# Squares of K summed over channels: one fp32 matmul, or a rounded high part and a low part in fp32r

## The chip, the cores and the metric

One Trainium2 chip, all 8 cores, one launch of the same program on each core with its own tokens and its own sequence. The metric is the time in microseconds of the slowest core; the time of a kernel is the median over its runs.

## The reference, cut to what matters

One inference step of a decoder layer: an S5 state-space branch and a forgetting-attention branch on the same normalised input, merged by gates, then an output projection and an FFN. All in float32. The change touches the norm of K alone:

```
z = rms_norm(x, norm_g) @ w_in
u, q, k, v, f_logit, gate_ssm, gate_att = split(z)
k = rms_norm(k.reshape(b, l, 8 heads, 128), k_g)    # x * rsqrt(mean(x*x) + eps) * g over the 128 channels of a head
```

K after this norm is an output of the kernel, and the attention scores are made from it.

## The kernel before, in words

Each core holds a window of T = 516 tokens (512 of the prompt that end with its own 64, and 4 of its sample sequence). x stands transposed in SBUF, channels on partitions. All large products take weights as units of 128x1024 floats that SyncE loads (`load`, L402 to L408), ScalarE rounds into a high part in fp32r (`hi_to`, L424) and VectorE subtracts into a low part (`lo_to`, L432). TensorE then makes three fp32r products, x high with w high, x low with w high, x high with w low (`product`, L442 to L446, and `window_product`, L456).

The work has two parts. First come 48 window units (steps m = 0 to 47; window tile i = m // 2 has two units): 8 tiles of u, 8 of K (i = 8 to 15), 8 of V, for all 516 tokens in two halves of 258 columns. From step 33 on units of the q product and of the gates stand between window units. Then come the rest of the gates, the attention, the GLU, the branches, the output projection and the FFN for the core's own 68 tokens; with the q units these are 416. The order of all engines is written out by hand: each engine has its own loop over m, and semaphores tie them together. How far ahead ScalarE and VectorE make parts is set by the rings of slots (`ahead`).

Around the change, for head h of K:

- Step m = 2h + 17: VectorE copies the tile out of PSUM, times the token's factor, into k_t (L1743). ScalarE squares it into `stage[h % 2]` (L980). Behind the Square ScalarE waits for the K sum of the head before (s_ks) and takes its square root into k_root (L986). VectorE makes the reciprocal (L1853) and the normed k_t (L1854) of that head before.
- Step m = 2h + 19: TensorE, behind its window unit, multiplies `ones` (128x128) with the squares, in two halves of 258 columns, into banks 6 and 7 (L1319), which sums them over the channels and spreads the sum over all partitions.
- In steps up to 23 TensorE has the sums over blocks of the state-space branch (L1180) behind the window unit, ahead of the K sum; in steps 25 to 32 it has two products with b_t (L1194), whose results ScalarE copies to bu_sb (L964) and GpSimd scales and adds (L780 to L785, six operations a step). When the last is done GpSimd starts its scan over the tokens (L761, L763, L764), in whose course and behind which it gathers the pages of the cache (L793), which the decode scores (L1371) read. At step 33 four units of q stand ahead of the K sum.
- VectorE's first V tile (L1751, L1752) overwrites `stage` and waits for all eight K sums.

The loads from unit U_REST on, into the slots that lie where the window was, wait until TensorE has used the last window unit but one (s_used) and ScalarE has copied the core's own columns out (s_xo). The larger ring after that has ten slots.

Of the kernel before, what the change touches and what calls it, by code (L numbers as in the profile page):

```python
# [16 lines left out]
F32R = mybir.dt.float32r  # L17
I32 = mybir.dt.int32
ALU = mybir.AluOpType
ACT = mybir.ActivationFunctionType  # L20
AX_X = mybir.AxisListType.X

P = 128
# [3 lines left out]
HEADS, D_SSM, D_FF = 8, 1024, 5632  # L27
OWN_P = SEQ // CORES
OWN = OWN_P + DEC_SEQ
T = SEQ + DEC_SEQ  # L30
HT = T // 2
# [72 lines left out]
KU_TILE, KK_TILE, KV_TILE = 0, 8, 16  # L104
# [67 lines left out]
def build(nc, a):  # L172
# [3 lines left out]
    def at(name, shape, dt, off):  # L176
        n = 4
        for d in shape[1:]:
            n *= d
        assert off + n <= limit, (name, off + n - limit)  # L180
        return nc.alloc_sbuf_tensor_at(name, shape, dt, offset=base + off)
# [32 lines left out]
    ones = rest("ones", [P, P])  # L214
# [8 lines left out]
    stage = rest("stage", [P, 2, T])  # L223
# [48 lines left out]
    k_t = at("k_t", [P, HEADS, T], F32, o_a)  # L272
# [3 lines left out]
    o_v1 = o_v + 2 * SLOT  # L276
# [3 lines left out]
    in_v = Area(o_v, o_v1)  # L280
# [11 lines left out]
    w_diag = in_w("w_diag", [P, 2, 2, BLOCKS, 16])  # L292
    w_prod = in_w("w_prod", [P, 2, 2, 2, BLOCKS, 16])
    in_w = Area(o_f, o_rest)
    w_f = at("w_f", [P, KD, F_COLS], F32, o_f)
    lf_t = in_w("lf_t", [HEADS, 5 * P])
    f_pad = in_w("f_pad", [P, 5 * P])
# [87 lines left out]
    ps = nc.alloc_psum_tensor("ps", [P, 8, 512], F32)  # L385
    sem = nc.alloc_semaphore
# [158 lines left out]
    def rest_of(eng, lo, hi, src, done):  # L545
        eng.tensor_tensor(lo, src, hi.bitcast(F32), ALU.subtract).then_inc(done, 1)
# [9 lines left out]
    s_sq, s_acc, s_sum, s_root = (sem(n) for n in (  # L556
        "squares", "squares_added", "squares_summed", "roots_ready"))
# [4 lines left out]
    s_win = sem("window_tile_copied")  # L562
    s_utr, s_un = sem("u_turned"), sem("u_nat_ready")
    s_ksq, s_ks, s_kr, s_kn = sem("k_squares"), sem("k_summed"), sem("k_root_ready"), sem("k_normed")
    s_vtr, s_vn, s_vout = sem("v_turned"), sem("v_nat_ready"), [sem("v_stored0"), sem("v_stored1")]
    s_vnew = sem("v_new_ready")
    s_pw, s_pwe, s_ptr, s_pn = sem("even_powers_ready"), sem("odd_powers_ready"), sem("powers_turned"), sem("powers_nat_ready")
# [36 lines left out]
    with nc.Block() as block:  # L604
# [229 lines left out]
        def _(act):  # L834
# [83 lines left out]
            for m in range(N_WIN * UW):  # L918
                i, s = divmod(m, UW)
                if m == 1:  # L920
                    roots()
                hi_to(act, ahead[u_win(m)])
                if m == 2:

                    act.wait_ge(s_rturn, 1)
                    act.activation(rstd[:, 0:SEQ], ps[:, 6, :], ACT.Copy)
                    act.activation(rstd[:, SEQ:T], ps[:, 7, 0:DEC_SEQ], ACT.Copy).then_inc(s_rspr, 1)
                for kind, n, u in small_behind(m):
                    hi_to(act, ahead[u])
                    if kind == "gate" and n % UD == UD - 1:  # L930
                        early_gate(n // UD, u)
                if m == Q_LAST:

                    act.wait_ge(s_used, PLACE["q", 2 * UD - 1] + 1)
                    act.wait_ge(s_hin, KH)
                    for t in range(2):
                        act.activation(q_nat[:, t * NT:(t + 1) * NT], ps[0:OWN, 4 + t, :], ACT.Copy, scale=r_own[:, 0:1])\
                           .then_inc(s_qev, 1)
                    act.wait_ge(s_qsq, 1)
                    act.activation(q_stat[:, :], q_stat[:, :], ACT.Sqrt, scale=1.0 / P, bias=consts[0:OWN, 0:1])\  # L940
                       .then_inc(s_qrt, 1)
                if m == Q_TURN_STEP:

                    act.wait_ge(s_qtr, 2)
                    for h in range(2):
                        act.activation(q_t[:, 4 * h:4 * h + 4, :], four(4 + h), ACT.Copy, scale=qg_scaled[:, :])\
                           .then_inc(s_qt, 1)
                if 0 <= m - TURN_STEP < W_STEPS:
                    powers(m - TURN_STEP)
                if 0 <= m - TURN_STEP - 1 < W_STEPS:  # L950
                    own_channels(m - TURN_STEP - 1)
                if m == BU_STEP - 1:

                    act.wait_ge(s_uz, 1)
                    for j in range(4):
                        r = slice(32 * j, 32 * j + 32)
                        act.activation(uz[r, :, j, :], u_own[r, :, :], ACT.Copy).then_inc(s_uz, 1)
                t = m - BU_STEP
                if 0 <= t < KH:
                    act.wait_ge(s_bu, t + 1)  # L960
                    if t >= 2:
                        act.wait_ge(s_hin, t - 1)
                    for c in range(2):
                        ins = act.activation(bu_sb[:, t % 2, c, :, :], four(4 + c), ACT.Copy)  # L964
                    ins.then_inc(s_buc, 1)
                if m == XO_STEP:

                    act.wait_ge(s_used, HI_PHASES[0])
                    act.activation(xo_hi[:, :, :], xn_hi[:, :, PAST:T].bitcast(F32), ACT.Copy).then_inc(s_xo, 1)
                    act.activation(xo_lo[:, :, :], xn_lo[:, :, PAST:T].bitcast(F32), ACT.Copy).then_inc(s_xo, 1)  # L970
                if s < UW - 1:
                    continue
                h = i - KK_TILE
                if 0 <= h < HEADS:
                    act.wait_ge(s_win, i + 1)
                    if h >= 2:
                        act.wait_ge(s_ks, h - 1)
                    else:
                        act.wait_ge(s_utr, KH - 1 + h)
                    act.activation(stage[:, h % 2, :], k_t[:, h, :], ACT.Square).then_inc(s_ksq, 1)  # L980
                h = i - 1 - KK_TILE
                if 0 <= h < HEADS:
                    act.wait_ge(s_ks, h + 1)
                    if h:
                        act.wait_ge(s_kn, h)
                    act.activation(two(k_root[:, :]), pair(3), ACT.Sqrt, scale=1.0 / P, bias=eps).then_inc(s_kr, 1)  # L986
                h = i - KV_TILE
                if 0 <= h < HEADS:
                    act.wait_ge(s_win, i + 1)
                    act.dma_start(a["v_out"][:, h, :], stage[:, h % 2, PAST:T]).then_inc(s_vout[h % 2], 16)  # L990
# [138 lines left out]
        def _(pe):  # L1129
# [96 lines left out]
            for m in range(N_WIN * UW):  # L1226
                i, s = divmod(m, UW)
# [16 lines left out]
                if m == 2:  # L1244
# [3 lines left out]
                    for b in range(5):  # L1248
                        at_b = (6, b * P) if b < 4 else (7, 0)
                        cols = min(P, T - b * P)  # L1250
                        mm = pe.matmul(ps[:, at_b[0], at_b[1]:at_b[1] + cols], f_root[:, 0, b:b + 1].broadcast_to([P, P]),
                                       ident[:, 0:cols], start=True, stop=True)
# [8 lines left out]
                if m == Q_TURN_STEP:  # L1261
                    pe.wait_ge(s_qn, 1)
                    for h in range(HEADS):
                        mm = pe.transpose(ps[:, 4 + h // 4, (h % 4) * OWN:(h % 4 + 1) * OWN],
                                          q_nat[:, h * P:(h + 1) * P], ident[0:OWN, 0:OWN])
# [9 lines left out]
                if s == 0 and 0 <= t < KH:  # L1275
# [8 lines left out]
                    for b in range(BLOCKS):  # L1284
                        mm = pe.transpose(ps[0:PB, 6 + t % 2, b * P:(b + 1) * P], stage[:, t % 2, b * PB:(b + 1) * PB],
                                          ident[:, :])
# [17 lines left out]
                if m == LF_STEP:  # L1304
                    pe.wait_ge(s_lf, 1)
                    for b in range(5):
                        mm = pe.transpose(ps[0:HEADS, 4 + b // 4, (b % 4) * P:(b % 4 + 1) * P],
                                          lf_w[:, 0, b * HEADS:(b + 1) * HEADS], ident[:, :])
                    mm.then_inc(s_lftr, 1)
                h = i - 1 - KK_TILE  # L1310
                if 0 <= h < HEADS:

                    pe.wait_ge(s_ksq, h + 1)
                    if h:
                        pe.wait_ge(s_kr, h)
                    else:
                        pe.wait_ge(s_un, KH)
                    for half in range(2):
                        mm = pe.matmul(ps[:, 6 + half, 0:HT], ones[:, :], stage[:, h % 2, half * HT:(half + 1) * HT],  # L1319
                                       start=True, stop=True)  # L1320
                    mm.then_inc(s_ks, 1)
                h = i - 1 - KV_TILE
                if 0 <= h < HEADS:
# [75 lines left out]
            for k in range(N_GATES * UD - G_EARLY):  # L1399
# [9 lines left out]
                if k == 3:  # L1409

                    pe.wait_ge(s_gate, G_EARLY // UD)
                    for h in range(HEADS):
                        mm = pe.transpose(ps[0:DEC_SEQ, 4 + h // 4, (h % 4) * P:(h % 4 + 1) * P], v_s[:, h, :],
                                          ident[:, :])
# [42 lines left out]
            for n in range(N_GLU * UH):  # L1457
# [11 lines left out]
                if 0 <= b < DEC_GROUPS:  # L1469
# [7 lines left out]
                    for p in range(4):  # L1477
                        mm = pe.transpose(ps[:, 2 + b % 2, p * P:(p + 1) * P],
                                          scores[:, (4 * b + p) * P:(4 * b + p + 1) * P], ident[:, :])
# [108 lines left out]
        def _(eng):  # L1588
# [177 lines left out]
            for m in range(N_WIN * UW):  # L1766
                i, s = divmod(m, UW)
# [58 lines left out]
                if m == CQ_STEP:  # L1826
                    eng.wait_ge(s_cq, 1)
                    eng.tensor_copy(c_row[:, :].unsqueeze(2), ps[:, 5, 0:HEADS + 2].rearrange("p (r e) -> p r e", e=2)
                                    [:, :, 0:1]).then_inc(s_cqc, 1)
                t = i - 2 - KU_TILE  # L1830
                if s == 0 and 0 <= t < KH:
                    eng.wait_ge(s_utr, t + 1)
# [324 lines left out]
```

## Time and profile before

| | us |
|---|---|
| runs of the kernel before | 1075.12 (median), 1074.69, 1081.45 |
| the profiled execution, its time | 1077.21 |
| its span on the slowest core (core 3) | 1075.4 |
| spans of the cores 0 to 7 | 1065.4, 1073.7, 1072.1, 1075.4, 1074.7, 1069.5, 1066.9, 1075.3 |
| TensorE busy, weight loads, VectorE, ScalarE, GpSimd | 1017.6, 692.8, 775.0, 607.6, 312.4 |

The span goes from the first to the last instruction; the execution's own time is 1.8 us longer. PE is TensorE's matmuls, PEld its weight loads, DVE is VectorE, ACT ScalarE, POOL GpSimd, SP SyncE (SPq its queue of DMAs). A name with brackets behind a row, as [3.40 <-DMA w_raw], is the time for which the engine was idle ahead of it, and what it had waited for.

### The profile page before, as it was taken

The page shows a single profiled execution, that of the slowest core. Times are in us where ns is not written, and L with a number is a line of the kernel's source. Part 1 is how long each engine was busy: PE and PEld are TensorE (multiplying, and loading weights), DVE is VectorE, ACT ScalarE, POOL GpSimd, SP SyncE. Part 2 cuts the span into 40 slices and gives each one's busy share as a digit, 9 for nine tenths or more (in the row PEclk, how much of TensorE's full clock was granted, in tenths as well). Part 3 has the DMA queues.
Part 4 walks back from the last instruction along what each step waited for, and adds up shares of the span by engine and source line. Part 5 has one row for each costly group of instructions (what it writes and reads, how often), then busy time and mean ns, then how long its engine had stood idle before and what let it go on. Part 6 is the DMA issues. An engine that isn't in the chain of part 4 may idle for free.

```text
span 1075.4 us, 15992 instructions; the slowest of 8 cores (1065.4 to 1075.4 us)
## 1 busy us (share of the span) xinstructions
PE 1017.6 (95%) x6202; PEld 692.8 (64%) x6202; DVE 775.0 (72%) x988; ACT 607.6 (57%) x741; POOL 312.4 (29%) x509
## 2 busy tenths in 40 slices
PE   5999999999999999799888998999999999999998
PEld 4899999899788886455544554544444544454444
DVE  5966778555675547657666988887787878887776
ACT  5423343323443537555755777776676666766665
POOL 2684440455998888512130000000000000000000
PEclk9999999999999999999899999999999999999999
DMA  9432140323665669999999999999999999999996
GB/s 281 135 93 68 60 138 21 89 62 105 214 211 180 190 206 277 279 322 333 319 317 316 337 329 338 325 326 336 323 343 323 329 335 325 343 325 339 326 327 222
DMA packets 75451, 270.63 MB, mean 252 GB/s; under 512 B 10140, under 2 KB 10308, under 8 KB 74540
## 3 DMA queue, kind: packets, MB, share of 16 engines
q1 hardware_dynamic: 68976, 251.12, 72.4%
q0 software_dynamic: 5248, 18.22, 5.2%
q8 instruction: 49, 0.80, 0.3%
q10 hardware_dynamic: 1152, 0.28, 0.1%
q14 instruction: 26, 0.21, 0.1%
HBM read 268.40 MB, written 1.18 MB: 251 GB/s over the span
## 4 chain that ended last, share of the span: by engine, by line
PE 34%; DMA 33%; POOL 15%; DVE 8%; ACT 4%; issue 4%; SPq 0%; POOLq 0%; ACTq 0%; DVEq 0%
PE ps L456 16%; DMA w_raw<-w_up 15%; DMA w_raw<-w_down 10%; DVE w_lo L432 5%; PE ps L446 5%; POOL h_prod L761 5%; POOL hs L764 4%; POOL h_t L763 4%; PE ps L442 4%; PE ps L443 3%; ACT w_hi L424 3%; DMA w_raw<-w_out 2%; DMA w_raw<-w_gate 2%; DMA page<-cache_v,idx 2%; DMA x_raw<-x_t 1%
## 5 line engine op out<-in xcount | busy, mean ns | idle before, releaser
L432 DVE TENSOR_TENSOR w_lo<-w_raw,w_hi 128x1024 fp32r<-128x1024 f32 x464 | 568.7, 1235 | 258.5 <-ACT w_hi L424 250.2
L424 ACT ACTIVATE w_hi<-w_raw 128x1024 fp32r<-128x1024 f32 x464 | 489.1, 1059 | 422.5 <-PE ps L456 122.4
L456 PE MATMUL ps<-xn_hi,w_hi 128*128 128x258 f32 x768 | 160.7, 291 | 0.0
L456 PE MATMUL ps<-xn_lo,w_hi 128*128 128x258 f32 x768 | 156.4, 285 | 0.1
L442 PE MATMUL ps<-w_hi,x_hi 128*68 128x512 f32 x352 | 140.2, 398 | 4.1 <-ACT w_hi L424 3.5
L443 PE MATMUL ps<-w_hi,x_lo 128*68 128x512 f32 x352 | 138.4, 393 | 0.0
L456 PEld LDWEIGHTS ps<-xn_hi,w_hi 128*128 128x128 f32 x768 | 120.8, 191 | 3.6 <-issue 1.6
L446 PE MATMUL ps<-w_lo,x_hi 128*68 128x512 f32 x352 | 115.6, 410 | 5.4 <-DVE w_lo L432 0.8
L456 PEld LDWEIGHTS ps<-xn_lo,w_hi 128*128 128x128 f32 x768 | 119.8, 191 | 0.9 <-DVE xn_lo L1655 0.5
L456 PE MATMUL ps<-xn_hi,w_lo 128*128 128x258 f32 x768 | 102.1, 286 | 0.0
L456 PEld LDWEIGHTS ps<-xn_hi,w_lo 128*128 128x128 f32 x768 | 97.6, 192 | 0.8 <-issue 0.8
L446 PEld LDWEIGHTS ps<-w_lo,x_hi 128*68 128x68 f32 x352 | 39.9, 138 | 64.3 <-DVE w_lo L432 55.0
L442 PEld LDWEIGHTS ps<-w_hi,x_hi 128*68 128x68 f32 x352 | 48.5, 138 | 48.5 <-ACT w_hi L424 17.6
L442 PE MATMUL ps<-w_hi,h_hi 128*68 128x512 f32 x176 | 69.8, 397 | 1.9 <-ACT w_hi L424 1.7
L443 PE MATMUL ps<-w_hi,h_lo 128*68 128x512 f32 x176 | 69.2, 393 | 0.0
L443 PEld LDWEIGHTS ps<-w_hi,x_lo 128*68 128x68 f32 x352 | 48.6, 138 | 26.9
L446 PE MATMUL ps<-w_lo,h_hi 128*68 128x512 f32 x176 | 57.9, 410 | 3.1 <-DVE w_lo L432 0.2
L761 POOL TENSOR_TENSOR h_prod<-hs,coef 128x128 f32<-128x128 f32 x66 | 49.3, 747 | 5.1
L764 POOL TENSOR_TENSOR hs<-h_t,hs 128x64 f32<-128x64 f32 x68 | 45.7, 673 | 5.3
L763 POOL TENSOR_TENSOR h_t<-h_prod 128x64 f32<-128x64 f32 x68 | 41.7, 613 | 5.3
L446 PEld LDWEIGHTS ps<-w_lo,h_hi 128*68 128x68 f32 x176 | 19.6, 138 | 33.7 <-DVE w_lo L432 29.7
L442 PEld LDWEIGHTS ps<-w_hi,h_hi 128*68 128x68 f32 x176 | 24.2, 138 | 25.4 <-ACT w_hi L424 9.9
(387 smaller groups left out, 1264.6 us busy)
## 6 DMA issues: line engine op xcount, KB each, us to landing
w_raw<-w_up SPq DMA_DIRECT2D x176, 512.0 KB, 12.6
w_raw<-w_down SPq DMA_DIRECT2D x88, 512.0 KB, 12.6
w_raw<-w_gate SPq DMA_DIRECT2D x64, 512.0 KB, 6.7
w_raw<-w_kvu SPq DMA_DIRECT2D x48, 512.0 KB, 5.7
w_raw<-w_out SPq DMA_DIRECT2D x32, 512.0 KB, 9.8
w_raw<-w_q SPq DMA_DIRECT2D x16, 512.0 KB, 5.8
w_raw<-w_br_ssm SPq DMA_DIRECT2D x16, 512.0 KB, 10.0
w_raw<-w_br_att SPq DMA_DIRECT2D x16, 512.0 KB, 5.9
```

Of the source, the lines that this page charges most:

```text
L424: act.activation(w_hi[hi_slot[n]][:, :], w_raw[s][:, :], ACT.Copy).then_inc(s_hi, 1)
L432: eng.tensor_tensor(w_lo[s][:, :], w_raw[s][:, :], w_hi[hi_slot[n]][:, :].bitcast(F32), ALU.subtract)\
L442: pe.matmul(out, hi(KU * j + kt), whi[:, cols], start=j == 0 and kt == 0, stop=False)
L443: pe.matmul(out, lo(KU * j + kt), whi[:, cols], start=False, stop=False)
L446: mm = pe.matmul(out, hi(KU * j + kt), wlo[:, kt * NT:(kt + 1) * NT], start=False, stop=j == units - 1 and kt == KU - 1)
L456: mm = pe.matmul(ps[:, bank + half, 0:HT], w[:, kt * P:(kt + 1) * P], x[:, s * KW + kt, half * HT:(half + 1) * HT], start=first, stop=last ...
L761: step(pool, pool.tensor_tensor(h_prod[:, :, :, :], x.unsqueeze(1).broadcast_to([P, 2, 2, STILES]), coef[:, :, :, :], ALU.mult))
L763: step(pool, pool.tensor_tensor(h_t[:, :, :], h_prod[:, :, 0, :], h_prod[:, :, 1, :], ALU.add))
L764: step(pool, pool.tensor_tensor(hs[:, :, :, t], h_t[:, :, :], hs[:, :, :, t], ALU.add))
```

## The change

The squares are written once as before, into `stage`, and once more as fp32r into k_sq. VectorE subtracts the second from the first into k_sq_lo, in the step between (m = 2h + 18), behind its w_lo of that step. The K sum is made of four fp32r matmuls with `ones_r`, a copy of `ones` in fp32r, in place of two in fp32. The Square waits for the subtraction of two heads before, in place of the K sum of two heads before, and for the K sum of the head before. The new tiles lie in an area that held the small tables of the discretisation.

```diff
@@ -292,6 +292,10 @@
     w_diag = in_w("w_diag", [P, 2, 2, BLOCKS, 16])
     w_prod = in_w("w_prod", [P, 2, 2, 2, BLOCKS, 16])
     in_w = Area(o_f, o_rest)
+    k_sq = at("k_sq", [P, T], F32R, in_v.o)
+    k_sq_lo = at("k_sq_lo", [P, T], F32R, in_v.o + T * 4 + 16)
+    ones_r = at("ones_r", [P, P], F32R, in_v.o + 2 * T * 4 + 32)
+    assert in_v.o + (2 * T + P) * 4 + 32 <= o_v1
     w_f = at("w_f", [P, KD, F_COLS], F32, o_f)
     lf_t = in_w("lf_t", [HEADS, 5 * P])
     f_pad = in_w("f_pad", [P, 5 * P])
@@ -562,6 +566,7 @@
     s_win = sem("window_tile_copied")
     s_utr, s_un = sem("u_turned"), sem("u_nat_ready")
     s_ksq, s_ks, s_kr, s_kn = sem("k_squares"), sem("k_summed"), sem("k_root_ready"), sem("k_normed")
+    s_klo = sem("k_squares_low_parts")
     s_vtr, s_vn, s_vout = sem("v_turned"), sem("v_nat_ready"), [sem("v_stored0"), sem("v_stored1")]
     s_vnew = sem("v_new_ready")
     s_pw, s_pwe, s_ptr, s_pn = sem("even_powers_ready"), sem("odd_powers_ready"), sem("powers_turned"), sem("powers_nat_ready")
@@ -974,10 +979,16 @@
                 if 0 <= h < HEADS:
                     act.wait_ge(s_win, i + 1)
                     if h >= 2:
-                        act.wait_ge(s_ks, h - 1)
+                        act.wait_ge(s_klo, h - 1)
                     else:
                         act.wait_ge(s_utr, KH - 1 + h)
+                    if h:
+                        act.wait_ge(s_ks, h)
+                    else:
+                        act.wait_ge(s_root, 2)
+                        act.activation(ones_r[:, :], ones[:, :], ACT.Copy)
                     act.activation(stage[:, h % 2, :], k_t[:, h, :], ACT.Square).then_inc(s_ksq, 1)
+                    act.activation(k_sq[:, :], k_t[:, h, :], ACT.Square).then_inc(s_ksq, 1)
                 h = i - 1 - KK_TILE
                 if 0 <= h < HEADS:
                     act.wait_ge(s_ks, h + 1)
@@ -1310,14 +1321,16 @@
                 h = i - 1 - KK_TILE
                 if 0 <= h < HEADS:

-                    pe.wait_ge(s_ksq, h + 1)
+                    pe.wait_ge(s_ksq, 2 * h + 2)
+                    pe.wait_ge(s_klo, h + 1)
                     if h:
                         pe.wait_ge(s_kr, h)
                     else:
                         pe.wait_ge(s_un, KH)
                     for half in range(2):
-                        mm = pe.matmul(ps[:, 6 + half, 0:HT], ones[:, :], stage[:, h % 2, half * HT:(half + 1) * HT],
-                                       start=True, stop=True)
+                        for x in (k_sq, k_sq_lo):
+                            mm = pe.matmul(ps[:, 6 + half, 0:HT], ones_r[:, :], x[:, half * HT:(half + 1) * HT],
+                                           start=x is k_sq, stop=x is k_sq_lo)
                     mm.then_inc(s_ks, 1)
                 h = i - 1 - KV_TILE
                 if 0 <= h < HEADS:
@@ -1827,6 +1840,10 @@
                     eng.wait_ge(s_cq, 1)
                     eng.tensor_copy(c_row[:, :].unsqueeze(2), ps[:, 5, 0:HEADS + 2].rearrange("p (r e) -> p r e", e=2)
                                     [:, :, 0:1]).then_inc(s_cqc, 1)
+                h = i - 1 - KK_TILE
+                if s == 0 and 0 <= h < HEADS:
+                    eng.wait_ge(s_ksq, 2 * h + 2)
+                    rest_of(eng, k_sq_lo[:, :], k_sq[:, :], stage[:, h % 2, :], s_klo)
                 t = i - 2 - KU_TILE
                 if s == 0 and 0 <= t < KH:
                     eng.wait_ge(s_utr, t + 1)
```

`rest_of(eng, lo, hi, src, done)` (L546) is `eng.tensor_tensor(lo, src, hi.bitcast(F32), ALU.subtract).then_inc(done, 1)`.

## Rows read from the trace of the kernel before

**Rows 1.** The page: TensorE's and others' busy time; the DMA share in 40 slices
```profile
PE 1017.6 (95%) x6202; PEld 692.8 (64%) x6202; DVE 775.0 (72%) x988; ACT 607.6 (57%) x741; POOL 312.4 (29%) x509
...
DMA  9432140323665669999999999999999999999996
```

**Rows 2.** Windows: length, busy PE, PEld, DVE, ACT, POOL, granted clock, DMA share, GB/s
```profile
150.00:290.00 140.00, 136.60 (x1037) 129.56 (x1036) 88.76 (x124) 54.37 (x101) 69.35 (x107) 1.00 0.32 96
290.00:410.00 120.00, 119.82 (x823) 101.62 (x822) 69.63 (x72) 52.51 (x54) 107.30 (x163) 1.00 0.64 198
...
415.00:420.00 5.00, 5.00 (x30) 3.29 (x30) 5.00 (x5) 3.41 (x4) 4.35 (x5) 1.00 0.98 288
...
440.00:1065.00 625.00, 590.12 (x2989) 310.58 (x2989) 479.33 (x467) 419.21 (x446) 30.67 (x32) 0.99 1.00 326
```

**Rows 3.** Chain of waits in the K stretch: start us, us, what
```profile
181.53 0.93 PE ps L1319 x4
...
226.11 0.92 PE ps L1194 x4
227.03 0.87 PE ps L1319 x4
...
234.63 5.81 PE ps L456 x48
...
241.35 0.87 PE ps L1319 x4
...
262.38 3.92 DMA w_raw<-w_q
```

**Rows 4.** Records of the K sum (ns min/median/max), and the page's group of a window product
```profile
L1319 PE MATMUL ps<-stage,ones x32: 378/381/437, 166.2 to 275.1; 128*128 128x258 f32 x32
...
L456 PE MATMUL ps<-xn_hi,w_hi 128*128 128x258 f32 x768 | 160.7, 291 | 0.0
```

**Rows 5.** Timeline of VectorE and ScalarE in steps 27 and 28: start us, us
```profile
230.85 1.23 DVE L432 TENSOR_TENSOR w_lo<-w_raw,w_hi 128x1024 fp32r<-128x1024 f32 x1 [5.61 <-ACT w_hi L424]
...
232.00 0.69 DVE L1743 TENSOR_TENSOR k_t<-ps,rstd 128x516 f32<-128x516 f32 x1
...
232.72 0.64 ACT L980 ACTIVATE stage<-k_t 128x516 f32<-128x516 f32 x1 [1.32 <-DVE k_t L1743]
...
233.26 0.67 ACT L986 ACTIVATE k_root<-ps,consts 128x516 f32<-128x516 f32 x1
...
237.33 1.06 ACT L424 ACTIVATE w_hi<-w_raw 128x1024 fp32r<-128x1024 f32 x1 [3.40 <-DMA w_raw<-w_kvu]
237.38 0.76 DVE L1854 SCALAR_TENSOR_TENSOR k_t<-k_t,vecs,k_root 128x516 f32<-128x516 f32 x1
...
238.42 1.23 DVE L432 TENSOR_TENSOR w_lo<-w_raw,w_hi 128x1024 fp32r<-128x1024 f32 x1 [0.29 <-ACT w_hi L424]
```

**Rows 6.** Timeline of GpSimd beside VectorE, step 28 and from 275 us
```profile
239.04 1.11 POOL L780 TENSOR_TENSOR hs<-bu_sb,f_fac 128x272 f32<-128x272 f32 x1 [3.10 <-ACT bu_sb L964]
240.11 0.63 POOL L781 TENSOR_TENSOR hs<-bu_sb,f_fac 128x272 f32<-128x272 f32 x1
...
242.02 0.78 POOL L784 TENSOR_TENSOR hs<-hs,bu_im 128x272 f32<-128x272 f32 x1
...
275.13 0.32 POOL L763 TENSOR_TENSOR h_t<-h_prod 128x64 f32<-128x64 f32 x1
...
276.32 5.29 DVE L432 TENSOR_TENSOR w_lo<-w_raw,w_hi 128x1024 fp32r<-128x1024 f32 x4
...
276.57 1.19 POOL L763 TENSOR_TENSOR h_t<-h_prod 128x64 f32<-128x64 f32 x1
```

**Rows 7.** Who waited for whom, late stretches: us in total, times, longest us
```profile
PEld ps L1371 <- DMA page<-cache_k,idx: 3.3, 1, 3.3
...
ACT w_hi L424 <- DMA w_raw<-w_up: 66.5, 127, 2.5
...
SPq L408 <- PE ps L456: 196.7, 27, 37.5
```

## The prediction

> **What bounds the kernel now.** I read first the busy shares and the row of DMA tenths [rows 1]. TensorE is busy 95% of the span, and the DMA engines show 9 in nearly every slice from the middle on. An average over such different stages says little, so the windows by stretch come next [rows 2]. From 150 to 290 us, where K is made, TensorE is busy 136.6 of 140.0 us and the DMA share is only 0.32; from 290 to 410 us it is busy 119.8 of 120.0 us at a DMA share of 0.64. At 415 us the share jumps to 0.98 and stays at 1.00 until 1065 us. So the kernel has two halves. Up to about 412 us each step costs what TensorE's queue holds. After that the weights come as fast as the DMA engines bring them, and ScalarE waits for w_up again and again (127 waits) [rows 7]. The second half begins when TensorE gets there: the loads of the larger ring wait for the last window units, so a first half that is shorter by x moves the whole second half forward by x. SyncE's loads wait for TensorE in the first half, too [rows 7].
>
> The chain of waits says the same for the K stretch: it is TensorE all the way, one window unit (48 matmuls, 5.81 us), then the small products behind it, then the K sum, L1319, then the next unit, without a gap [rows 3]. The K sum is thus on the path with its whole length.
>
> **What is removed and added on TensorE.** The K sum is made 8 times (h = 0 to 7, steps m = 19, 21, ... 33), each time two fp32 matmuls of 258 columns. The trace has 32 records for these 16 matmuls, so each fp32 matmul runs as two records [rows 4]. In the chain the four records take 0.93 us where they follow the sums of the blocks (m = 19, 21, 23) and 0.87 us where they follow the b_t products (m = 25 to 31) [rows 3]; for m = 33 I take 0.87 too. In all 3 x 0.93 + 5 x 0.87 = 7.14 us.
>
> In their place stand four fp32r matmuls of 128 partitions by 258 columns, high and low for each half. That is exactly the shape of the window products: L456 has one record per matmul (the group of 768 is 48 units x 8 tiles x 2 halves) [rows 4], and 48 of them take 5.81 us [rows 3], so 0.121 us each and 0.48 us for four. The weights are reloaded with each matmul there as here. The number of records stays at 32; only each becomes shorter. The loss when TensorE goes from fp32 to fp32r falls once in each such step before and after. Saved: 3 x (0.93 - 0.48) + 5 x (0.87 - 0.48) = 1.35 + 1.95 = 3.30 us. The bounds: the new sum can't cost less than 0.48 by any row here, and if a product with a fresh start cost as much as an fp32 record now, the saving is 0.
>
> Records and rule can be compared here. Rows 4 show two records for an fp32 matmul and one for fp32r. The Trainium skill, "FP8 and Floating Point Precision", section "TensorE Precision Notes", says that true FP32 takes four passes through the array; if an fp32r product is one, 8 passes a head become 4 and the K sums fall to half of 7.14 us. By that rule the saving would be 3.6 us instead of 3.3; the rows of L456 are nearer, so they decide.
>
> **What is added on ScalarE.** Eight more Squares of 128x516, 0.64 us each, the second starting 0.55 us after the first by the pitch of the two rows [rows 5], and once a Copy of ones, smaller than a Square. The Square is also moved behind the wait for the K sum of the head before. That wait was already there, directly behind the Square, for the Sqrt, and the sum was then long over: in the step at 232 us the Square waits for k_t, made at 232.0 to 232.7, while the K sum before it had begun at 227.03 and lasted 0.87 [rows 3, 5]. So the reordering costs nothing, and the Sqrt comes 0.55 us later. Behind it ScalarE's next w_hi waits 3.40 us for its load anyway [rows 5]; that idle time hides 0.55 us and, at h = 0, the Copy. The new wait for the roots (only at h = 0) is for something done over 100 us earlier.
>
> **What is added on VectorE.** Eight subtractions of 128x516, k_sq_lo. The rows show 1.23 us for the same operation with 1024 columns and 0.69 for a product of 516 columns [rows 5]; half of the first is 0.62, so between 0.62 and 0.69, I take 0.69. VectorE has time: it is busy 88.8 of 140 us there [rows 2]. The question is whether the low part is ready when TensorE comes to it, since that wait would hold up TensorE's queue, with the next window unit behind it.
>
> The tightest case is the head whose sum stands at 241.35 us [rows 3, 5]. In the old trace VectorE ends k_t at 238.14 (237.38 + 0.76) and starts w_lo at 238.42. With the Sqrt 0.55 us later the reciprocal and k_t are 0.55 later as well, so w_lo starts at about 238.6 to 238.7, the subtraction stands behind it at about 239.8 and ends at 240.5. TensorE comes to the K sum at 241.35 - 0.39 = 240.96, as one K sum lies between (227.03). Margin 0.5 us. By the same working the head after it has about the same; the ones before have 1 us and more, as no such VectorE queue is behind them or its load comes later, and at m = 33 four q units stand before the sum. One thing eats into the margin. GpSimd works just then: its L780 took 1.11 us, L781 0.63 [rows 6], and VectorE can lose the time of one such operation. Four w_lo beside GpSimd's scan took 5.29 us, 1.32 each, where the operation behind a single w_lo starts 1.15 us after it [rows 5], so one short operation of GpSimd costs 0.1 to 0.2 us [rows 6]. A long one of 0.63 would bring the low part to 241.1, some 0.1 to 0.2 us too late. I put 0.1 us in all for that, with 0 and 2 x 0.3 as ends.
>
> **Sum.** 3.30 - 0.10 = 3.2 us less on TensorE by the end of m = 33. Nothing of this stretch is given back before 412 us, as TensorE is full to then, and the DMA-paced half starts 3.2 us earlier. The profiled execution took 1077.2 us (span 1075.4); by the sum it would be 1074.0 and its span 1072.2. The median of the runs shown is 2.1 us below that execution, 1075.12, so the forecast for it is 1075.1 - 3.2 = 1071.9 us.
>
> **Rivals.**
> 1. *The DMA half swallows it.* If the stream of weights after 415 us were limited by something that doesn't move with TensorE, the 3.2 us become waiting there: 1075.1 us. For it: 650 us at a DMA share of 1.00 [rows 2]. Against it: before 412 us the share is 0.64, so the stream isn't ahead of TensorE, and the loads wait for TensorE [rows 7].
> 2. *GpSimd's scan sets the path.* The chain leaves TensorE at 262.4 us for the last w_q load, ScalarE's bu_sb and GpSimd, whose scan stands ahead of most page gathers in its queue [rows 3], and TensorE waits 3.3 us for a page behind it [rows 7]. The scan starts after seven of the eight K sums: 3 x 0.45 + 4 x 0.39 = 2.9 us earlier; the last subtraction on VectorE lies beside its first operations and can hold one up by 0.6. Then 2.3 us are gained: 1072.8 us. Against it: while TensorE waits there the weights go on landing at a share of 1.00, so the wait shouldn't move the end.
> 3. *Slower: the low part comes late.* If GpSimd, once it has the port that it shares with VectorE, kept it for all six operations of a step (L784 begins at 242.02 and takes 0.78, as does the last, so until about 243.5 us) [rows 6], the subtraction would end at 244.2 and TensorE would wait 3.2 us. That can happen to three heads (at 227, 241 and 256 us; at 212 GpSimd has nothing yet, at 274 the four q units cover it): 9.7 us lost against 3.3, so 1075.1 + 6.4 = 1081.5 us. It decides from a wait of 3.3 / 3 = 1.1 us per head. For it: GpSimd's h_t beside w_lo takes 1.19 us, where it is 0.32 alone [rows 6], so the two do exclude each other. Against it: in the four w_lo in a row VectorE gets its turn after each single operation of GpSimd [rows 6]. The Trainium skill, "SBUF — State Buffer", section "SBUF: two separate sides", calls this an exclusive lock, held for a whole instruction, which a VectorE operation with two SBUF inputs needs against a reading GpSimd; so each such wait is for one instruction, not for six, and the rows agree.
> 4. *The change doesn't do what it says*, and the fp32r products run as two records each like the old ones: eight records of 0.22 us per head in place of four, 7.1 us more: 1082.2 us. Against it: one record per matmul at L456 [rows 4].
>
> **Chances.** Forecast 0.66; rival 1: 0.14; rival 2: 0.12; rival 3: 0.05; rival 4: 0.03. The range holds the forecast, rival 2 and rival 1. Its upper end is rival 1 with 0.5 us for scatter (two of the three runs before lie 0.4 apart), 1075.6. Its lower end is the forecast less 1.7 us, by which the spans of cores 1 and 3, both among the slow ones, differ (1073.7 and 1075.4), as which core is slowest can change: 1070.2. About 1% is what a measurement of this kernel can tell from no change, here 10.8 us; no case above reaches it on either side. Faster by over 1%: 0.01, within: 0.97, slower: 0.02.
>
> **What would show it.** In the changed profile the line of the K sum should have 32 records of about 0.28 us, their four in the chain 0.48 us or little more; the step from one window unit to the next with a K sum 7.2 us instead of 7.6 in the b_t steps. The Squares are 16, VectorE has 8 subtractions of about 0.69 us, and TensorE waits for them no more than 0.3 us at any head. The DMA share should reach 0.98 about 3 us earlier, and the span end earlier by the same. I am wrong if TensorE's idle time before the K sums exceeds 1 us in all (rival 3), if the four records take 0.8 us or more (rival 4), or if the jump of the DMA share comes earlier and the end doesn't (rival 1).

## The result, and the profile after

The changed kernel takes 1078.3 us (median of 22 runs) where the kernel before takes 1075.0. The ratio is 1.0024, with an interval of 1.0016 to 1.0032, so it is 2.6 us slower (1.7 to 3.4). Forecast was 3.2 us less. By more than 1% nothing moved. (The medians count all runs while the ratios, by which differences are given here, leave out those in which a die ran longer at a lower granted clock, and as two of the four chips used gave one or both dies a granted clock near 0.9, where the kernel before took 1088 and 1090 us, their runs are given only as ratios to the kernel before on the same chip or by the undisturbed die.)

What TensorE does for the sums came out nearly as forecast. These are the records of the new K sum on core 3, high parts and low parts, then the subtraction (ns min/median/max):

```profile
L1332 PE MATMUL ps<-k_sq,ones_r x16: 281/366/595, 164.9 to 279.2; 128*128 128x258 f32 x16
...
L1332 PE MATMUL ps<-k_sq_lo,ones_r x16: 279/283/419, 165.1 to 279.3; 128*128 128x258 f32 x16
...
L550 DVE TENSOR_TENSOR k_sq_lo<-stage,k_sq x8: 695/942/1135, 160.9 to 273.1; 128x516 fp32r<-128x516 f32 x8
```

32 records again. Those of the low parts take 0.28 us where the records were 0.38 before [rows 4]; of the high parts the first of each sum is longer (0.37 us at 201 us, 0.48 at 232 us), so their median is 0.37. Records overlap, and what a sum costs TensorE is read from the chain. The subtraction takes 0.69 to 0.75 us in the first four heads and 1.13 or 1.14 in the last four, where GpSimd works beside it; the median of 0.94 lies between the two groups. The chain of waits of the same core (start us, us, what) shows both the gain and the loss:

```profile
178.96 0.84 PE ps L1191 x8
179.80 3.96 issue
183.77 1.20 PE ps L1332 x4
184.97 8.05 PE ps L460 x48
...
201.00 0.54 PE ps L1332 x4
...
216.20 1.20 PE ps L1205 x4
217.40 0.86 PE ps L1332 x4
218.26 6.89 PE ps L460 x48
...
232.79 0.48 PE ps L1332 x4
```

At 201 and 233 us four records take 0.54 and 0.48 us, where they took 0.93 and 0.87 [rows 3]; forecast was 0.48 for each. At 179.80, in step 21 (h = 1), TensorE stands for 3.96 us ahead of its K sum. Then the sum takes 1.20 us, and the window unit behind it 8.05 us in place of 5.8. The page calls the wait "issue", as it had no releaser to name; VectorE's timeline shows it:

```profile
176.00 3.38 DVE L1870 RECIPROCAL k_root<-k_root 128x516 f32<-128x516 f32 x1
179.41 0.76 DVE L1871 SCALAR_TENSOR_TENSOR k_t<-k_t,vecs,k_root 128x516 f32<-128x516 f32 x1
180.09 1.22 DVE L436 TENSOR_TENSOR w_lo<-w_raw,w_hi 128x1024 fp32r<-128x1024 f32 x1
...
182.08 0.74 DVE L1732 TENSOR_REDUCE w_sum<-w_prod 128x16 f32<-128x256 f32 x2
182.97 0.69 DVE L550 TENSOR_TENSOR k_sq_lo<-stage,k_sq 128x516 fp32r<-128x516 f32 x1
```

The low part ends at 183.66, and TensorE goes on at 183.77. The squares of this head had been ready since 168 us (ScalarE's second Square starts at 167.39 and takes 0.62), two steps ahead of the sum. VectorE was busy all the time with what stands ahead in its queue: the powers of step 19 (build_powers), the scan of past_lf, the reciprocal of the head before, w_lo, and the products with b_state. The windows of this core (length, busy PE, PEld, DVE, ACT, POOL, granted clock, DMA share, GB/s) show the second half of the loss:

```profile
180.00:185.00 5.00, 1.23 (x6) 1.26 (x7) 4.82 (x10) 1.45 (x6) 0.00 (x0) 0.81 0.00 0
185.00:190.00 5.00, 5.00 (x25) 5.00 (x25) 4.54 (x7) 1.85 (x3) 0.00 (x0) 0.51 0.01 3
190.00:195.00 5.00, 5.00 (x44) 5.00 (x44) 2.28 (x3) 1.88 (x5) 0.00 (x0) 1.00 0.00 0
...
217.00:222.00 5.00, 5.00 (x30) 4.96 (x29) 1.83 (x2) 2.63 (x5) 2.37 (x4) 0.66 0.03 10
```

Behind the stand TensorE's granted clock is 0.51, which is the lower of its levels, 1.2 GHz, and 25 records fit where 44 do at 1.00. So on core 3 step 21 costs 3.96 + (1.20 - 0.54) + (8.05 - 5.81) = 6.9 us, against a gain of 3 x (0.93 - 0.54) + 5 x (0.87 - 0.48) = 3.1 for the eight sums: 3.8 us more. Core 3 is the extreme case. The wait is the same on all eight cores (3.96 or 3.97 us), but the unit behind it takes 6.60 to 7.08 us on the other seven, where the step costs 5.4 to 5.7 us, so 2.3 to 2.5 more than is gained. The runs say 2.6.

At 217 us the clock is low once more, behind a wait of 2.9 us for uz. That place waited before, too. In the changed kernel the clock fell there on cores 0, 3, 5 and 7, among them the three slowest; in the kernel before on cores 4 and 7. Core 0 has both places in its chain:

```profile
181.04 3.97 issue
185.01 1.20 PE ps L1332 x4
186.21 6.60 PE ps L460 x48
...
216.75 2.18 PE ps L1205 x4
218.94 0.86 PE ps L1332 x4
219.80 6.85 PE ps L460 x48
```

Without the fall these last three take 1.18, 0.48 and 5.8 us (cores 1, 2, 4 and 6), so it costs core 0 2.4 us more. Each kernel has one trace, and how much of this second loss is the change's isn't shown.

On the slowest core, core 0, the windows by stretch are the counterpart of [rows 2]:

```profile
150.00:290.00 140.00, 132.37 (x1009) 126.98 (x1008) 90.52 (x128) 56.70 (x108) 66.84 (x100) 0.96 0.27 86
290.00:410.00 120.00, 119.18 (x815) 100.73 (x813) 72.51 (x74) 50.10 (x51) 107.30 (x163) 1.00 0.58 196
...
440.00:1065.00 625.00, 588.81 (x3013) 314.48 (x3012) 481.41 (x470) 419.48 (x447) 37.72 (x36) 0.99 1.00 328
```

Core 0's TensorE has 7.6 us of idle time in the K stretch, where core 3 of the kernel before had 3.4, and a granted clock of 0.96 there. The other two stretches are as they were.

### The profile page after: what moved, and what is told of

It is laid out like the page before. It is cut to its first block, busy times and chain, and to the rows that moved or that the text cites. A ratio compares the mean times of both kernels' runs of the same rounds, so it can differ in the third digit from the quotient of the medians.

```text
span 1076.4 us, 16009 instructions; the slowest of 8 cores (1066.0 to 1076.4 us)
## 1 busy us (share of the span) xinstructions
PE 1012.5 (94%) x6202; PEld 695.4 (65%) x6202; DVE 782.4 (73%) x996; ACT 611.3 (57%) x750; POOL 317.4 (29%) x509
## 3 DMA queue, kind: packets, MB, share of 16 engines
HBM read 268.40 MB, written 1.18 MB: 250 GB/s over the span
## 4 chain that ended last, share of the span: by engine, by line
PE 40%; DMA 28%; POOL 15%; DVE 8%; ACT 5%; issue 4%; SPq 0%; POOLq 0%; ACTq 0%; DVEq 0%
PE ps L460 16%; DMA w_raw<-w_up 13%; DMA w_raw<-w_down 8%; PE ps L450 7%; PE ps L446 5%; DVE w_lo L436 5%; PE ps L447 5%; POOL h_prod L766 5%; POOL hs L769 4%; POOL h_t L768 4%; ACT w_hi L428 3%; DMA page<-cache_v,idx 2%; DMA x_raw<-x_t 1%; PE ps L1191 1%; DMA page<-cache_k,idx 1%
## 5 line engine op out<-in xcount | busy, mean ns | idle before, releaser
L460 PEld LDWEIGHTS ps<-xn_lo,w_hi 128*128 128x128 f32 x768 | 122.2, 194 | 0.0
L766 POOL TENSOR_TENSOR h_prod<-hs,coef 128x128 f32<-128x128 f32 x66 | 51.6, 782 | 5.1
```

The costliest lines, as they stand in the source:

```text
L460: mm = pe.matmul(ps[:, bank + half, 0:HT], w[:, kt * P:(kt + 1) * P], x[:, s * KW + kt, half * HT:(half + 1) * HT], start=first, stop=last ...
L766: step(pool, pool.tensor_tensor(h_prod[:, :, :, :], x.unsqueeze(1).broadcast_to([P, 2, 2, STILES]), coef[:, :, :, :], ALU.mult))
```

## The experiments

Theory A: the late low part at h = 1 and the clock's fall behind it. Rival B: the added work of ScalarE and VectorE, or the root that comes later, wherever they stand. Rival C: the saving doesn't reach the end.

**The low part made early.** The edit, in VectorE's loop:

```diff
-                h = i - 1 - KK_TILE
-                if s == 0 and 0 <= h < HEADS:
-                    eng.wait_ge(s_ksq, 2 * h + 2)
-                    rest_of(eng, k_sq_lo[:, :], k_sq[:, :], stage[:, h % 2, :], s_klo)
...
+                h = i - KK_TILE
+                if s == UW - 1 and 0 <= h < HEADS:
+                    eng.wait_ge(s_ksq, 2 * h + 2)
+                    rest_of(eng, k_sq_lo[:, :], k_sq[:, :], stage[:, h % 2, :], s_klo)
                 w = (m - TURN_STEP) // 2 + 1
                 if (m - TURN_STEP) % BATCH == 0 and 1 <= w < STILES // BATCH:
```

> Edit: the kernel after the change, but VectorE makes the low part in the step of its Square (m = 2h + 17), behind times_b and ahead of build_powers and the reciprocal, in place of the step after. Theory A (the change is slower because TensorE waited 4 us at step 21 for the low part, which stood in VectorE's queue behind build_powers, the scan, the reciprocal and w_lo, and because its granted clock fell behind that wait): the wait and the fall at 185 to 190 us are gone, the K sums take 0.48 to 0.53 us, step 21's unit 5.8 us, and the time is 3 us below the kernel before (1072 against 1075). Rival B (what costs is the added work of ScalarE and VectorE and the later root, wherever they stand): it stays at the kernel before or above, 1075 to 1078.

Measured: 1072.0 us against 1075.35, ratio 0.9972 (0.9961 to 0.9982), 3.0 us faster, within 0.2 us of the forecast for the change. At the first b_t product the clock fell on none of the eight cores. Chain of this kernel, core 3:

```profile
179.67 0.54 PE ps L1332 x4
180.21 5.81 PE ps L460 x48
...
208.51 0.48 PE ps L1332 x4
208.99 5.81 PE ps L460 x48
```

VectorE makes the low part at once behind the products with b_state, ahead of the powers:

```profile
167.46 0.74 DVE L1732 TENSOR_REDUCE w_sum<-w_prod 128x16 f32<-128x256 f32 x2
168.35 0.70 DVE L550 TENSOR_TENSOR k_sq_lo<-stage,k_sq 128x516 fp32r<-128x516 f32 x1
169.00 0.06 DVE L510 MEMSET pw<- 128x4 f32 x1
```

All the work of the change is still there, and so is the later root. Rival B falls.

**High part only.** TensorE adds the high part twice; there is no subtraction and no wait for one, and ScalarE's Square waits for the K sum of two heads before in its place (K's sum of squares is then another number).

```diff
-                    pe.wait_ge(s_klo, h + 1)
...
-                        for x in (k_sq, k_sq_lo):
-                            mm = pe.matmul(ps[:, 6 + half, 0:HT], ones_r[:, :], x[:, half * HT:(half + 1) * HT],
-                                           start=x is k_sq, stop=x is k_sq_lo)
+                        for part in range(2):
+                            mm = pe.matmul(ps[:, 6 + half, 0:HT], ones_r[:, :], k_sq[:, half * HT:(half + 1) * HT],
+                                           start=part == 0, stop=part == 1)
```

> Edit: the kernel after the change without the low part: TensorE adds the fp32r high part twice (so the sum of squares is of other numbers, four matmuls as before), VectorE subtracts nothing and TensorE waits for nothing of it; the two Squares on ScalarE stay. Theory A: 3.3 us saved on TensorE, all of it carried to the end: 1071.8 against 1075. Rival C (the fp32r sums save nothing that reaches the end, since the half that the DMAs pace swallows it): 1075, within 0.7. Rival B, if it is the later root that costs: at or above 1075.

Measured: 1072.1, ratio 0.9971 (0.9960 to 0.9981). The four fp32r records are worth 3.1 us at the end, and the early subtraction of the kernel above costs nothing that could be measured. Rival C falls.

**The wait alone.** The kernel before, with fp32 sums, and only this:

```diff
+                h = i - 1 - KK_TILE
+                if s == 0 and 0 <= h < HEADS:
+                    eng.sem_inc(s_klo, 1)          # in VectorE's queue, where the change subtracts
...
                     pe.wait_ge(s_ksq, h + 1)
+                    pe.wait_ge(s_klo, h + 1)
```

> Edit: the kernel before, fp32 sums, with nothing added but the wait: VectorE raises a semaphore where the changed kernel subtracts, and TensorE waits for it ahead of its K sum. Theory A: a wait of about 3 us at step 21 (VectorE's queue gets to that place at 184.2 us, TensorE to its sum at 181.5, less the 0.69 of the subtraction) and none above 0.3 at the others; behind it a lower granted clock for one window unit, 1 to 2.5 us more; in all 3 to 6 us slower than before, 1078 to 1081. Rival B: no change, within 1 us of before.

Measured: 1079.4, ratio 1.0043 (1.0030 to 1.0056), 4.6 us slower. Chain, core 3:

```profile
182.08 2.84 issue
184.91 1.38 PE ps L1321 x4
186.30 7.03 PE ps L456 x48
```

2.84 + (1.38 - 0.93) + (7.03 - 5.81) = 4.5 us at this one place, and 4.4 to 4.5 by the same working on the other seven cores. The wait slows the kernel without any of the change's work.

**The sum made twice**, in fp32, to see what a microsecond of TensorE in the K stretch is worth at the end:

```diff
-                    for half in range(2):
+                    for half in (0, 1, 0, 1):
                         mm = pe.matmul(ps[:, 6 + half, 0:HT], ones[:, :], ...)
```

> Edit: the kernel before with each fp32 K sum made twice (the second overwrites the first with the same numbers): 32 more records on TensorE, nothing else. If the time of TensorE before 412 us carries to the end one for one: 8 x 0.87 = 7 us slower, 1082. If the half that the DMAs pace swallows it (rival 1 of the prediction): 1075 to 1076.

Measured: 1082.8, ratio 1.0066 (1.0052 to 1.0080), 7.1 us. The chain has 1.80 us where it had 0.93. Each microsecond of the first half reaches the end, within the interval.

**The wait filled.** The changed kernel, and at h = 1 TensorE makes 32 products nobody needs where it had stood idle:

```diff
+                    if h == 1:
+                        for _ in range(32):
+                            pe.matmul(ps[:, 6, 0:HT], ones_r[:, :], k_sq[:, 0:HT], start=True, stop=True)
+                    pe.wait_ge(s_klo, h + 1)
```

> Edit: the kernel after the change, and at h = 1 (step 21), where TensorE stood idle for 4 us ahead of its K sum, it first makes 32 fp32r products of 128x258 into the bank that the sum then overwrites (3.9 us at 0.121 us each), and only then waits for the low part. Theory A with the clock as a part of its own: the wait itself stays (it is filled), but the granted clock stays at 1.00 behind it, so that the K sum takes 0.54 instead of 1.20 us and the next unit 5.8 instead of 8.05 us: 2.5 to 3 us faster than the changed kernel, 1075.0 to 1076.0, equal to the kernel before. Rival (the clock's fall is given back or costs nothing at the end, the idle wait is all): as the changed kernel, 1078.

> The kernel with the filled wait once more, as one die of its first chip was disturbed in nearly all runs; there the undisturbed die stood 1.8 us above the kernel before (mean span of its cores) and 2.1 below the changed kernel. Theory A with the clock as a part of its own: 2 to 3 us below the changed kernel, 1075.5 to 1077. Rival (the fall of the clock costs nothing at the end): 1078 to 1079.

Measured: on the undisturbed die of the first chip the mean span of its four cores (median over the executions) is 1.8 us above the kernel before, 1069.4 against 1067.6. The single executions of the kernel before range from 1065.7 to 1071.7 there, so this says little. The second time, on another chip, the ratio is 1.0003 (0.9989 to 1.0017). The changed kernel itself was run on neither of the two. Chain, core 3, first time:

```profile
180.95 3.92 PE ps L1331 x32
184.87 0.03 issue
184.90 0.75 PE ps L1335 x4
185.65 5.81 PE ps L460 x48
```

TensorE comes to the sum as late as before, but the unit behind it takes 5.81 us and not 8.05: (1.20 - 0.75) + (8.05 - 5.81) = 2.7 us at this place on core 3. On all eight cores of both traces the unit takes 5.76 to 5.81 us; against the other seven cores of the changed kernel that is 1.2 to 1.5 us. From 1.0024 to 1.0003 are 2.3 us at the end, though the two intervals just overlap. So that useless work gave back what the clock's fall had cost is shown at its place; how much of it reaches the end is only roughly known. The windows of the same core have a granted clock of 1.00 there, where the changed kernel had 0.51:

```profile
185.00:190.00 5.00, 5.00 (x42) 5.00 (x43) 4.54 (x8) 2.13 (x4) 0.00 (x0) 1.00 0.02 3
```

The idle time and the clock are two separate losses.

**One head, then two heads early.** The low part of h = 1 alone (of h = 1 and 2) is made in the step of its Square, the others in the step after.

```diff
+                if s == UW - 1 and h == 1:          # second kernel: 1 <= h <= 2
+                    eng.wait_ge(s_ksq, 2 * h + 2)
+                    rest_of(eng, k_sq_lo[:, :], k_sq[:, :], stage[:, h % 2, :], s_klo)
```

> Edit: the kernel after the change with one low part alone moved, that of h = 1, into its Square's step ahead of build_powers; the other seven stay in the step after. Theory A with step 21 as the only place: as the kernel with all eight moved, 1072 (0.997 of before). If the other heads' low parts cost something too: 1073 to 1077.

Measured: undisturbed die 1068.1 against 1067.6 (the scatter is that named above), no gain that can be told from scatter. That missed, and the chain says why (core 3):

```profile
194.67 1.02 issue
195.69 0.72 PE ps L1332 x4
196.41 5.81 PE ps L460 x48
```

Step 21 has no wait any more, and step 23 has one of 1.0 us: TensorE comes there at 194.7 us, 6.3 us earlier than in the changed kernel (201.0), and the low part of h = 2 stands behind VectorE's reciprocal and w_lo and ends at 195.6. In the changed kernel the wait at h = 1 had hidden it.

> The kernel with the low part of h = 1 alone moved, once more for the same reason. Its trace showed that the wait at step 21 is gone and one of 1.0 us stands at step 23, for the low part of h = 2. Theory A as it then stands (the wait moved on by one head, with the clock's fall at the first b_t product of 1 us or so): 2 us above the kernel with all eight moved, 1074 to 1075. If step 21 were the only place: 1072.

> Edit: the kernel after the change with the low parts of h = 1 and h = 2 moved into their Squares' steps, the other six in the step after. If those two heads are the places (VectorE's queue behind build_powers of steps 19 and 23 and the reciprocals): no wait at steps 21 and 23 and the time of the kernel with all eight moved, 1072 to 1073. If the tight case of the prediction (steps 29 and 31) costs, too: waits of 0.2 us there and 1073 to 1074.

Measured on one chip: 0.9981 (0.9967 to 0.9996) for one head, 0.9961 (0.9946 to 0.9976) for two; the intervals overlap. In the second the sums at steps 21 and 23 take 0.54 us and none waits, on all eight cores. The single head is short of the gain of 3.1 us by its wait, 1.02 + (0.72 - 0.54) = 1.2 us: that makes 1.9, and 2.0 were measured. This agreement is in part luck, as the clock fell behind the wait at the first b_t product on seven of the eight cores of its repeated trace, and on three with two heads early. The tight case of the prediction, the heads of steps 29 and 31, shows as a single wait of 0.18 to 0.34 us on three of the eight cores of the repeated single-head kernel.

**The wait at the first b_t product**, which was there before the change. First uz was copied ahead of ScalarE's w_hi of step 24; then VectorE's decay was moved ahead of its w_lo as well. Both have the early low part.

```diff
+                if m == BU_STEP - 1:
+                    act.wait_ge(s_uz, 1)            # the four copies to uz, moved up
+                    ...
                 hi_to(act, ahead[u_win(m)])
...
+                if m == LATER_STEP:                 # second kernel only
+                    eng.wait_ge(s_lat, 1)
+                    ...
                 lo_to(eng, ahead[u_win(m)])
```

> Edit: the kernel with the early low part (1072.0), and ScalarE copies u_own to uz ahead of its w_hi of step 24 in place of behind it, where it had waited for a load. TensorE's idle time of 2 to 3 us ahead of the first b_t product, and the fall of the clock behind it where there was one, go: 2.5 to 4 us less, 1068 to 1069.5. If the time of that wait is made up for later: 1072.

> Edit: the kernel with the early low part, with uz ahead of w_hi in step 24 (as in the run before), and VectorE's decay (which the first b_t product waits for too) ahead of its w_lo in step 24. With uz alone moved TensorE's wait had gone over to the decay, 2 us long. Theory: the wait and the clock's fall at the first b_t product go, 2.5 to 3.5 us below the kernel with the early low part: 1068.5 to 1069.5. Rival: the wait goes on to something third, 1071 to 1072.

Measured: uz alone 1064.8 against 1067.6 on the undisturbed die, 2.8 us less, which is no more than what the early low part brings by itself, so the forecast of 2.5 to 4 us on top of it missed. The wait went over to the decay (chain, core 1):

```profile
203.50 5.47 DMA w_raw<-w_kvu
...
210.08 1.23 DVE w_lo L436
...
211.41 0.30 DVE decay L1822
...
211.90 1.15 PE ps L1205 x4
```

With both moved the unit ahead runs straight into the product (chain, core 0; so it does on all eight cores), and the ratio is 0.9948 (0.9927 to 0.9968), 5.6 us below the kernel before. It is the fastest version here, 2.6 us below the early low part alone by the ratios, but the two were measured on different chips and the intervals still overlap.

```profile
201.53 5.89 PE ps L460 x48
207.43 0.92 PE ps L1205 x4
208.34 0.48 PE ps L1332 x4
```

## Why the prediction was wrong

- *What bounds the kernel, and that time saved before 412 us reaches the end:* right. Doubled sums cost 7.1 us (5.6 to 8.6), the 7.14 us at which the prediction put them; rival 1 is out.
- *The saving on TensorE, 3.30 us:* right in size. The chain has 0.54 us for three of the sums and 0.48 for five, where 0.48 was forecast, so 3.1 us are saved, and the kernels without a wait are 3.0 and 3.1 us faster.
- *ScalarE's Squares and the later root, 0 us:* right.
- *The wait for the low part, 0.1 us:* this is the step that failed. The prediction worked out the head at 241 us and said of "the ones before" that they "have 1 us and more, as no such VectorE queue is behind them or its load comes later". VectorE's queue delays h = 1 as well, and it is a longer one. The trace of the kernel before has VectorE at the place of the subtraction, behind the sums of step 20, at 183.38 + 0.75 = 184.13 us (timeline, core 3):

```profile
183.38 0.75 DVE L1719 TENSOR_REDUCE w_sum<-w_prod 128x16 f32<-128x256 f32 x2
184.27 1.23 DVE L432 TENSOR_TENSOR w_lo<-w_raw,w_hi 128x1024 fp32r<-128x1024 f32 x1
```

  TensorE comes to its K sum at 181.53 [rows 3], or 181.13 with the sum of step 19 shorter by 0.40. With 0.69 for the subtraction that is a wait of 3.7 us, and 3.96 was measured. All of it could be read beforehand. The same words were wrong for h = 2, too: once h = 1 is early, TensorE waits 1.0 us for that low part. I had looked for the smallest margin in the steps from 24 on, by a model of VectorE's step that holds there (w_lo, k_t, root, reciprocal), and carried its result to steps with other work in them.
- *Rival 3, slower by the low part:* right in the sign and in what TensorE waits for; that this rival had the right sign is luck, as its mechanism and its heads are wrong. GpSimd holding the port for six operations is not what happened; at step 21 GpSimd had nothing to do (busy 0.00 from 180 to 190 us). At the heads for which it was meant the waits in the changed kernel are 0 to 0.39 us (four waits, on three of the eight cores), so GpSimd held VectorE up by one operation at a time. The Trainium skill ("SBUF — State Buffer", "SBUF: two separate sides") says that the shared port is held for a whole instruction; the subtraction's 1.13 us beside GpSimd, 0.44 longer than alone, agree with that.
- *The price of a wait:* the prediction counted a wait by its length. The clock's fall added 0.66 + 2.24 = 2.9 us to 3.96 on core 3, and 1.4 to 1.7 on the other cores.
- *Rivals 2 and 4:* rival 4 is out by the records. Rival 2 isn't told apart by size: 3.0 and 3.1 us lie nearer to 3.2 than to its 2.3, but the intervals (from 1.9 us on) hold both.

Worked out from step 21 and the gain, the change costs 2.3 to 2.5 us on seven cores and 3.8 on core 3; measured are 2.6 (1.7 to 3.4). What stays open is how much of the loss at 217 us belongs to the change. The wait for uz was 2.6 us before and 2.9 after on core 3, and in both kernels it differs by core and execution with the landing of one load. The clock fell behind it on two of eight cores before and on four after; in the kernels that have no late low part in step 21 or 23 it was none (all heads early), two (high part only) and three (two heads early).

## What to carry to other kernels

Where a change adds a wait in a loop, work out the margin for each turn of the loop: when the waiting engine comes to it, and when the other engine's queue comes to the release. Turns differ by what else is written into them, and the engine's mean busy share (VectorE had a third of its time free) says nothing of it. A result that is needed late but made from inputs that are ready early belongs in the queue ahead of the long work, not behind. And when a wait is removed, look for the next one that it had covered before the gain is counted.

## What the runs showed of the hardware that was not expected

- An idle TensorE can cost more than the idle time. After 3.96 us of it the granted clock was 0.51 from 185 to 190 us on core 3, and a window unit took 8.05 us (6.60 to 7.08 on the other cores); after 2.84 us one took 7.03 (6.20 to 6.90 on the others); after 1.02 us it took 5.81, as always. With the same stretch filled by useless products it took 5.81.
- The length of the wait alone doesn't tell. At the first b_t product the unit behind a wait of 1.90 us took 6.99 us (single head early, core 1), and behind one of 3.04 us 5.80 (wait alone, core 5).
- That the clock hangs on TensorE's own activity, and not on the wait, is shown by the filled wait. The Trainium skill, "TensorE: Matmul & The Clock Gate", section "What's actually happening", has the clock gate set by how busy TensorE has been; the trace agrees (0.51 against 1.00).
- A VectorE subtraction of 128x516 took 0.69 us alone and 1.13 or 1.14 us with GpSimd at work beside it (four of the eight on core 3).
